# Convolution layers: the product of the two gates moved from VectorE to GpSimd, between GpSimd's weight loads

### What does this kernel compute?

```python
def conv_mixer(h, w_in, dw, dw_b, ln_g, ln_b, w_out):
    a, b, g = jnp.split(h @ w_in, 3, axis=-1)
    u = a * jax.nn.sigmoid(b)
    u = lax.conv_general_dilated(u, dw[:, None, :].astype(u.dtype), window_strides=(1,),
        padding=[(CONV_K // 2, CONV_K // 2)],
        dimension_numbers=('NWC', 'WIO', 'NWC'), feature_group_count=D_INNER) + dw_b
    u = jax.nn.silu(layer_norm(u, ln_g, ln_b))
    return (u * jax.nn.silu(g)) @ w_out
```

### Which lines change?

The 48 products z of each convolution layer are issued by GpSimd, with the same operands, instead of VectorE; all waits on z follow to GpSimd's counter. GpSimd's loads are reordered around them: the gate weights of feature tiles 0 to 3 and the output weights 0 and 1 ahead of the first product, then, after the three products of each feature tile, the gate weights four tiles on, and after every second feature tile one tile of output weights. The loads wait for the same events as before, and now also stand behind products in GpSimd's queue.

```diff
@@ tensor_program: conv_o
-                q.wait_ge(dve_done, ("z", l, 15, bi))
+                q.wait_ge(pool_done, ("z", l, 15, bi))
@@ scalar_program: rms_square
-                    q.wait_ge(dve_done, ("z", l - 1, 15, 2))
+                    q.wait_ge(pool_done, ("z", l - 1, 15, 2))
@@ scalar_program: conv_layer
-                            q.wait_ge(dve_done, ("z", l, (i - 2) // 3, (i - 2) % 3))
+                            q.wait_ge(pool_done, ("z", l, (i - 2) // 3, (i - 2) % 3))
@@ vector_program
-            def conv_z(l, ct, bi):
-                t0, n = BLKS[bi]
-                i = ct * 3 + bi
-                q.wait_ge(act_done, ("yb", l, ct, bi))
-                e.tensor_tensor(out=conv_out(ct, bi), in0=by_phase(TB[2 * (i % 2) + 1], bi), in1=by_phase(TB[2 * (i % 2)], bi), op=ALU.mult).then_inc(*dve_done.mark(("z", l, ct, bi)))
@@ vector_program: conv_layer
-                        if i >= 1:
-                            conv_z(l, (i - 1) // 3, (i - 1) % 3)
-                conv_z(l, 15, 2)
@@ gpsimd_program
+            def conv_z(l, ct, bi):
+                t0, n = BLKS[bi]
+                i = ct * 3 + bi
+                q.wait_ge(act_done, ("yb", l, ct, bi))
+                e.tensor_tensor(out=conv_out(ct, bi), in0=by_phase(TB[2 * (i % 2) + 1], bi), in1=by_phase(TB[2 * (i % 2)], bi), op=ALU.mult).then_inc(*pool_done.mark(("z", l, ct, bi)))
@@ gpsimd_program: conv_layer
+                for ct in range(4):
+                    conv_wg(l, j, ct)
+                conv_wo(l, j, 0)
+                conv_wo(l, j, 1)
                 for ct in range(16):
-                    conv_wg(l, j, ct)
-                    if ct % 2 == 1:
-                        conv_wo(l, j, ct // 2)
+                    for bi in BI:
+                        conv_z(l, ct, bi)
+                    if ct + 4 < 16:
+                        conv_wg(l, j, ct + 4)
+                    if ct % 2 == 1 and ct < 12:
+                        conv_wo(l, j, 2 + ct // 2)
```

### What does the profiler show before the change?

How to read it: one execution, slowest core, us unless ns; L and a number is a source line. 1 busy time by engine, 2 the same in 40 slices (tenths; PEclk the granted TensorE clock), 3 DMA queues, 4 the chain that set the end, 5 groups by cost and what they waited for, 6 DMA issues and landing times.

```text
span 1803.7 us, 29134 instructions; the slowest of 8 cores (1784.2 to 1803.7 us)
## 1 busy us (share of the span) xinstructions
PE 1600.9 (89%) x9353; PEld 857.5 (48%) x9496; DVE 1030.1 (57%) x1872; ACT 840.2 (47%) x1603; POOL 156.0 (9%) x249
## 2 busy tenths in 40 slices
PE   1479999997999899898877999989899998989895
PEld 0145665453544445444433656644345554444442
DVE  2264544694356566664565545549726466656486
ACT  1622222675346634446363222257724655454644
POOL 2011110110000000001120111001100000010000
PEclk8789999998999999999888999999899999999998
DMA  9467775566026452645953766437600626365043
GB/s 178 121 99 122 131 118 103 87 106 117 1 35 176 78 133 41 128 103 112 173 82 56 130 119 118 83 74 118 122 20 1 160 67 145 74 119 127 36 118 117
DMA packets 134019, 182.44 MB, mean 101 GB/s; under 512 B 15472, under 2 KB 62576, under 8 KB 133360
## 3 DMA queue, kind: packets, MB, share of 16 engines
q0 software_dynamic: 58080, 92.29, 35.1%
q1 hardware_dynamic: 75792, 88.28, 15.4%
HBM read 203.32 MB, written 47.19 MB: 139 GB/s over the span
## 4 chain that ended last, share of the span: by engine, by line
PE 68%; DMA 9%; DVE 8%; ACT 6%; issue 5%; SPq 2%; POOL 0%; DVEq 0%; ACTq 0%; POOLq 0%
PE ps L421 13%; PE ps L506 11%; PE ps L486 8%; PE ps L432 7%; PE ps L497 6%; PE ps L582 5%; DMA ADA<-rwout 3%; PE ps L557 3%; DVE TF L1074 3%; DMA AR<-adaw 2%; DVE AR L1019 2%; PE ps L422 2%; PE ps L583 2%; PE ps L507 2%; PE ps L543 2%
## 5 line engine op out<-in xcount | busy, mean ns | idle before, releaser
L421 PE MATMUL ps<-HT,WA 128*128 128x512 bf16 (+1 forms) x1312 | 275.0, 351 | 37.9 <-ACT HT L679 23.4
L506 PE MATMUL ps<-WB,HT 128*128 128x512 bf16 x1087 | 275.1, 393 | 7.5 <-ACT AR L866 4.4
L1024 DVE SCALAR_TENSOR_TENSOR XT<-ps,MOD,XT 128x512 f32<-128x512 f32 (+1 forms) x240 | 152.3, 658 | 176.8 <-PE ps L583 85.9
L421 PEld LDWEIGHTS ps<-HT,WA 128*128 128x128 bf16 x1344 | 131.9, 100 | 152.2 <-issue 45.7
L979 DVE TENSOR_TENSOR WB<-ps,FST 128x512 bf16<-128x512 f32 (+1 forms) x96 | 57.7, 602 | 215.3 <-ACT FST L695 215.3
L506 PEld LDWEIGHTS ps<-WB,HT 128*128 128x128 bf16 x1120 | 111.2, 101 | 144.3 <-issue 27.2
L432 PE MATMUL ps<-AR 128*128 128x320 bf16 x1024 | 161.7, 302 | 6.6 <-DMA AR<-WB 6.6
L965 DVE TENSOR_TENSOR AR<-ID,ARF 128x1152 bf16<-128x1152 bf16 x128 | 164.8, 1351 | 1.9 <-issue 0.3
L486 PE MATMUL ps<-AR 128*128 128x512 bf16 (+1 forms) x720 | 142.7, 352 | 18.0 <-DVE AR L1019 17.4
L695 ACT ACTIVATE FST<-ps 128x512 f32<-128x512 f32 (+1 forms) x96 | 50.4, 526 | 229.9 <-PE ps L422 229.0
L476 PE MATMUL ps<-HT,WA 128*128 128x512 bf16 (+1 forms) x662 | 136.0, 343 | 3.0 <-ACT TB L760 0.9
(11 more groups left out here) (183 smaller groups left out, 2588.0 us busy)
## 6 DMA issues: line engine op xcount, KB each, us to landing
st<-FST SPq DMA_DIRECT2D x160, 256.0 KB, 3.2
WA<-cwin POOLq DMA_DIRECT2D x32, 512.0 KB, 7.6
WB<-rwvg POOLq DMA_DIRECT2D x16, 1024.0 KB, 12.2
AR<-WB SPq DMA_DIRECT2D x256, 45.0 KB, 4.4
WA<-cwin POOLq DMA_DIRECT2D x32, 256.0 KB, 5.1
AR<-cwout POOLq DMA_DIRECT2D x16, 512.0 KB, 6.0
WA<-rwqk POOLq DMA_DIRECT2D x32, 256.0 KB, 6.2
FST<-ext SPq DMA_DIRECT2D x16, 512.0 KB, 4.5
```

Of the source, the lines that this page charges most:

```text
L421: e.matmul(pa[:, :n], lhsT=WA[sl][:, w_, kt, :], rhs=HT[:, kt, t0:t0 + n], start=(kt == 0), stop=False)
L506: e.matmul(pv[:], lhsT=HT[:, kt, t * 128:(t + 1) * 128], rhs=wv[:, kt, :], start=(kt == 0), stop=False)
L1024: e.scalar_tensor_tensor(out=XT[:, ft, t0:t0 + n], in0=pbank(key)[:, :n], scalar=MODS[l][:, 16 + ft, cond_of(bi):cond_of(bi) + 1], in1=XT[ ...
```

### How long did it take before?

| | before |
|---|---|
| time, median of 3 runs | 1800.45 us (1798.85 to 1840.43) |
| profiled execution, its own time | 1805.53 us |
| span of its slowest core (core 2) | 1803.7 us |
| PE busy | 1600.9 us (89%) |
| DVE busy | 1030.1 us (57%) |
| ACT busy | 840.2 us (47%) |
| POOL busy | 156.0 us (9%) |

### What happened to the run time?

Run time went up by 2.7%.

| | before | after |
|---|---|---|
| time, median | 1800.45 us | 1851.36 us |
| profiled execution, its own time | 1805.53 us | 1845.88 us |
| span of its slowest core | 1803.7 us | 1844.3 us |
| mean span of the 8 cores | 1792.7 us | 1838.8 us |
| gate stage of layer 0 / layer 2, mean of 8 cores | 72.4 / 71.4 us | 96.9 / 94.7 us |

The kernel became slower: the ratio of the times is 1.027, with a 95% interval of 1.0243 to 1.0297. The medians are over five executions each; two of each kernel ran over 2% longer, those of the kernel after with one die at a lower clock, and the ratio leaves these out (the other three have medians of 1800.19 and 1845.88 us). The gate stage is taken here from the first t0 of VectorE to the first matmul of the output projection. The two stages grew by 24.5 and 23.3 us, together 47.8 us; 2.7% of 1800 us is 48.6 us, and the mean spans differ by 46.1 us.

What follows compares the result with a forecast made beforehand. VectorE was taken to bound the gate stage at 4.54 us a feature tile; taking turns with GpSimd makes 3.6 + 2.8 = 6.4 us, 60 us more over 32 tiles: 1862 us predicted, range 1788 to 1905.

Steps and rivals of the forecast that it cites:

- the case without exclusion: Gate stage: the engines don't exclude each other, or only partly; TensorE sets the pace, about 20 us gained, 1781 us.
- Its terms: Gate stages: 5 us over 32 feature tiles, some 6 us less idle at each end, part of the slow output group.
- bounds from GpSimd's memset: GpSimd's product per 512 elements: 0.9 us for two reads, 1.36 with a write, from memset's 0.45 us.
- This term: Gate stage: 3.6 + 2.8 = 6.4 us a feature tile instead of 4.54; 1.9 x 32 = 60 us more.
- What the prediction left out of the sum: Gate stages: GpSimd's 24 load issues a layer, later gate weights, lower clock while TensorE starves; could add 10 to 40 us.

### Why was the prediction right?

**The result and its cause.** The prediction was a slowdown of more than 2%, 1862 us, because GpSimd's product would exclude VectorE's operations. Moving the product of the two gates from VectorE to GpSimd made the kernel 2.7% slower (interval 2.4 to 3.0%), about 48 us. The main cause is that GpSimd's product and VectorE's two normalizing operations (t0, then t1), each with two operands in SBUF, can't run at the same time: the work was moved off VectorE, but VectorE now stands still while it is done, and it is done at 1.16 us per 512 elements instead of 0.42. The gate stage grew from 72.4 to 96.9 us in layer 0 and from 71.4 to 94.7 us in layer 2. With one operand of the two VectorE operations read from PSUM and everything else as in the change, the kernel took 1784.3 us, a ratio of 0.990, while the same operand's place moved the kernel before by nothing (ratio 1.0006). The Trainium skill, "SBUF — State Buffer", section "SBUF: two separate sides", describes an exclusive lock on the port pair that the two engines share, held for a whole instruction, also between a GpSimd operation that reads SBUF and a VectorE operation with two SBUF inputs. The traces agree: t1 lasts 1594 ns instead of 692 beside the products and 687 ns when its second operand lies in PSUM, and what is blocked ends about 0.55 us behind a product.

**What bounds the stage.** The prediction said that VectorE bounds it with a period of 4.54 us a feature tile (three steps) and that TensorE needs 4.4. Right: when VectorE was relieved without being blocked, TensorE was busy in all of 20 us of the stage, with 4.33 us a feature tile, and the stage took 64.6 us.

**The gain that was there to be had.** It was put at 20 us, 1781 us, in the case without exclusion; the run with the PSUM operand gave 1784.3 us. Its terms were there too: at the end of layer 0's stage TensorE then stood idle for 2.38 us instead of 9.22, and its first output group took 3.40 us instead of 5.94. The change was thus not wrong in what it took away: against that run the exclusion and what hangs on it cost 32.3 us in layer 0's stage and 30.3 in layer 2's.

**The price of the product.** The prediction took 1.1 us per 512 elements, between bounds from GpSimd's memset, and 2.8 us a feature tile. Undisturbed it takes 1.158 us, and 0.669 us for 256 elements, together 2.99 us. The Trainium skill, "GPSIMD Engine Reference", section 3.1, has about 2.6 cycles an element at 1.2 GHz, measured there on fp32; the estimate from that is 1.11 us for 512, and the trace, of bf16, is close to it.

**The period.** The prediction added 3.6 us of VectorE and 2.8 us of GpSimd to 6.4 us a feature tile and so got 60 us more and 1862 us. Without loads between the products it is 5.77 us, 0.63 us less, or 20 us less over 32 feature tiles. This term was too large, since durations as the profile gives them don't add up end to end. First, 4.54 us less the product's 0.42, 0.42 and 0.28 is 3.42 us and not 3.6: 3.6 is the sum of the durations of t0 and t1 alone, and with the product they make 4.72 us in a period of 4.54. Second, an operation of 0.69 us that was held ends 0.55 us after its release, and a product of 0.67 us that was held ends 0.53 us behind VectorE's operation, so about 0.14 us passes at most changes of turn. That the real price of the product was 0.2 us above the 2.8 worked the other way.

**What the prediction left out of the sum.** It named GpSimd's load issues, later gate weights and a lower clock, with 10 to 40 us. Loads between the products cost 4.8 and 4.2 us, 9 in all: with no load between them the stages took 92.1 and 90.5 us. TensorE did wait for gate weights in layer 0's stage, 5.3 us on the slowest core and 18.3 us on core 2, and the granted clock fell inside the stage on some cores: it was 1.00, the higher of its two levels (2.4 GHz), from 400 to 410 us on core 4, but 0.83 on core 2, where TensorE had just waited 2.3 us for gate weights. Neither set the length of the stage, which was 96.9 to 97.0 us on every core. At the end of layer 0's stage, where TensorE stands idle, the clock fell to 0.50, the lower level (1.2 GHz), in the kernel before as well as after.

**How close the number is.** The two misses, 20 us too many for the period and about 9 us that weren't in the sum, partly cancelled, and 1851.4 us came out for 1862. The mechanism was foreseen; that the number is within 11 us is in part luck.

**Not the cause.** That the product reaches ScalarE later is not what makes the loss: in the run with the PSUM operand ScalarE still waited 9.7 us for products in layer 0's stage (12.8 us in the kernel after), and the kernel was faster than before. And with extra products on GpSimd that nobody waits for, added to the kernel before, the time rose by 4.0%, to 1874.2 us, and VectorE's own product of the gates went from 418 to 867 ns.

### What carries over to other kernels?

Before an elementwise operation is moved from VectorE to GpSimd, look at what VectorE does at that time: if VectorE sets the pace and its operations read two SBUF tensors, the two engines take turns, and the move adds GpSimd's longer duration to the path in place of VectorE's short one. If one operand of VectorE's operations can lie in PSUM, the move can pay (here 1% instead of a loss of 2.7%, in a run that left out the true LayerNorm values; what it costs to bring them into PSUM, no run shows). In the trace, blocked time counts as busy time: look for the same operation with a longer mean or maximum, not for idle time.

### What did the runs show of the hardware?

A load issue on GpSimd between two products makes VectorE's wait longer, though a load issue alone doesn't hold VectorE back: in the kernel before, GpSimd issued a load from 353.01 to 353.57 us, and the t1 that started at 353.41 lasted its usual 0.69 us. The kernel after, GpSimd's queue and VectorE's:

```profile
414.35 0.59 POOL L1259 DMA_DIRECT2D WA<-cwin  x1
414.94 0.71 POOL L1296 DMA_DIRECT2D AR<-cwout  x1
415.66 1.17 POOL L1255 TENSOR_TENSOR AR<-TB 128x512 bf16<-128x512 bf16 x1
```

```profile
413.80 1.15 DVE L1068 TENSOR_TENSOR TF<-AR,ARF 128x512 f32<-128x512 bf16 x1
415.06 2.33 DVE L1070 TENSOR_TENSOR TF<-TF,ARF 128x512 f32<-128x512 f32 x1
```

t0 ends at 414.95, as the second load issue begins. t1 is issued at 415.06, 0.60 us before the product is seen to start, and most of its 0.69 us could have passed in that time; it ends only at 417.39, 0.56 us behind the product's end at 416.83. It looks as if the product already held VectorE back while GpSimd was still busy with the load ahead of it. With no loads between the products the longest t1 was 1.58 us. Whether the record of the product starts late, or the product takes hold early, no run here tells.
